# First feed forward group on the scaled residual, its norm applied to the products; later tokens normalised in the first output stage

## The chip, the cores and the metric

One Trainium2 chip, one core of it. The metric is the device time of one execution in microseconds (us), a median of several runs. The core's engines are TensorE (PE in the profile; PEld is its weight load), VectorE (DVE), ScalarE (ACT), GpSimd (POOL) and SyncE (SP); each works through its own list of instructions in order, and semaphores tie the lists together.

## What is computed

One inference step of a decoder layer for 256 prompt tokens and 8 sample tokens, 264 in all. Only the end of it matters here: the residual behind the cross attention is normalised, and goes through a gated feed forward net.

```
x = layer_norm(ALPHA * x + cross_attend(x), g, b)        # post_norm, the second of three
...
gu = h @ w1                                              # 2048 -> 2 * 5632
y  = (silu(gu[..., :D_FF]) * gu[..., D_FF:]) @ w2        # 5632 -> 2048
x  = layer_norm(ALPHA * x + y, g, b)                     # the third
```

## The kernel before

Activations lie features first: a tile of 128 features by 264 tokens is a chunk, and 16 chunks make up the 2048 features. All weights come as float32 tiles, 1 MB a unit, and every product is made of three float32r matmuls: high part of the weights times high part of the activations, high times low, low times high. A unit is one weight tile of 16 chunks, 48 matmuls into one PSUM bank. For each unit SyncE loads the tile into `raw` (two buffers), ScalarE casts it into the high part `wh` (L494), VectorE subtracts to get the low part `wl` (L499), and TensorE multiplies (L514 to L516). Each of these is issued a unit ahead, in `upper_next` and `lower_next`; the cast for a unit waits until the unit two before it is multiplied, since it takes over its buffer.

The stages around the change, with their units: xo, 4 units, is the output projection of the cross attention; its units fill four banks each, `M[:, 0:4]` and then `M[:, 4:6]` with both banks of `psum_g` in turn, and VectorE adds them onto the residual `xf` (L1793 to L1808). Then the second norm, `layer_norm(1)`: VectorE has added up the chunks and their squares while xo ran (L1798, L1803, L1813), TensorE multiplies the sums by ones to add over partitions (L2298 and the function of L2178), VectorE makes mean and variance (L1647 to L1656), ScalarE takes log and exp for 1/std (L1102, L1104), and then five groups of chunks go through four steps: VectorE subtracts the mean (L1660) and multiplies by 1/std (L1666), ScalarE applies gain and bias (L1110) and casts the high part `xh` (L1117), VectorE subtracts the low part `xl` (L1674).

The feed forward net has three groups of hidden features: w1a (32 units) and w2a (16), w1b and w2b, w1c and w2c. In a w1 stage even units are gates and odd units values: ScalarE takes silu of the gate's bank into `sg` (L1203), VectorE multiplies the value's bank by it into `gu`, and splits that into `gh` and `gl` (L1822 to L1827). A w2 stage adds its bank onto the residual `xf` (L1869). TensorE's unit 0 of w1a takes each group of chunks as the norm finishes it. In w1a VectorE also updates the recurrent state of the 8 sample tokens, three steps of 1024 wide per token (L1843, L1846, L1849), whose loads and stores POOL issues.

The order of work is the order in which the code of each engine is written; nothing schedules it. All waits are on semaphores that count up.

Of the kernel before, what the change touches and what calls it, by code (L numbers as in the profile page):

```python
# [26 lines left out]
F32 = mybir.dt.float32  # L27
F32R = mybir.dt.float32r
# [7 lines left out]
P = 128  # L36
# [97 lines left out]
def build(nc, a, o):  # L134

    ctx = ExitStack()
    with ctx:
# [22 lines left out]
        xh = sb("xh", [P, KC, T], F32R)  # L160
        xl = sb("xl", [P, KC, T], F32R)
# [186 lines left out]
        ub = sb("ub", [P, 2, H, P], stack=sF)  # L348
        sF.close()
# [71 lines left out]
        SUMS, SQUARES = (0, 16, 18, 34), (0, 16, 20, 36)  # L421
# [7 lines left out]

        l_pe = steps("l_pe", ["sum", "var"])  # L430
# [6 lines left out]
        x_pe = steps("x_pe", ["sc", "ss", "pt", "st", "v0", "out", "v1", "so", "half"])  # L437
        x_act = steps("x_act", ["exp", "sexp", "pt", "mv", "oh", "row0", "row1", "soh"])
        x_dve = steps("x_dve", ["qz", "mx", "smx", "rc", "src", "spn", "pn", "xpz", "mv", "ol", "row2", "row3", "sol", "half", "sum"])
        gh_done, gl_done = sem("gh_done"), sem("gl_done")  # L440
        y_ready, y_out = sem("y_ready"), sem("y_out")
# [114 lines left out]
        XH, XL = (lambda k: xh[:, k]), (lambda k: xl[:, k])  # L556

# [276 lines left out]
        def _(act):  # L834
# [264 lines left out]
            def layer_norm(i, before={}, after={}):  # L1099

                wait(act, l_dve, "vmax", i)
                nc.scalar.activation(rstd[:], rstd[:], ACT.Ln, bias=LN_EPS).then_inc(l_act.sem, 1)  # L1102
                wait(act, l_act, "log", i)
                nc.scalar.activation(rstd[:], rstd[:], ACT.Exp, scale=-0.5).then_inc(l_act.sem, 1)  # L1104
                for g, part in enumerate(ln_parts(i)):
                    if g in before:
                        before[g]()
                    wait(act, l_dve, f"n{g}", i)
# [7 lines left out]
                    wait(act, l_act, f"a{g}", i)  # L1116
# [62 lines left out]
            act.preload_act_table_set("natural_log_exp_and_others")  # L1179
            for u in range(4):  # L1180
# [3 lines left out]
                if u == 3:  # L1184
                    wait(act, x_dve, "half")
                    nc.scalar.activation(xt[:, 4:6], xf[:, 12:14], ACT.Square)
                    act.wait_ge(psum_free, 4 * turn + u + 3)
                    nc.scalar.activation(xt[:, 6:8], xf[:, 14:16], ACT.Square).then_inc(sq_made, 1)
                    continue
                act.wait_ge(psum_free, 4 * turn + u + 3)  # L1190
                nc.scalar.activation(xt[:, 4 * (u % 2):4 * (u % 2) + 4], xf[:, 4 * u:4 * u + 4],
                                     ACT.Square).then_inc(sq_made, 1)
            layer_norm(1)
            act.preload_act_table(ACT.Silu)
            for s1_, s2_, first, nk in GROUPS:
                turn, n = STAGES[s1_]
                with act.Fori(0, n) as i:
                    for u in range(4):
                        upper_next(act, i + turn, u)
                        if u % 2 == 0:  # L1200
                            unit_done(act, i + turn, u)
                            act.wait_ge(psum_free, i * 4 + (4 * turn + u + 2))
                            nc.scalar.activation(sg[:], psum_g[:, 0, 0:T], ACT.Silu).then_inc(psum_free, 1)  # L1203
# [16 lines left out]
        def _(dve):  # L1220
# [1179 lines left out]
```

## Time and profile before

| what | value |
|---|---|
| median of three runs | 1633.62 us (1633.57 to 1634.74) |
| the profiled execution, its own time | 1636.82 us |
| its span, first to last instruction | 1634.9 us |
| mean granted TensorE clock | 0.984 |
| TensorE busy | 1555.5 us, 95% of the span |
| VectorE busy | 889.7 us, 54% |
| ScalarE busy | 630.5 us, 39% |
| POOL busy | 189.4 us, 12% |

The rows further down come from the trace of that one execution. A row of the table by stretch gives each engine's busy time in that stretch. A row of a timeline gives start, duration, engine, line of the kernel, operation, output and inputs; the time in brackets is how long the engine stood idle before it, and what ended that. Durations of matmuls overlap each other, so a unit's time is read from the spacing of units, not from the sum of durations.

### The profile page before, as it was taken

How to read it: one execution, taken by the hardware profiler on the slowest of the kernel's cores; microseconds unless marked ns; L12 is line 12 of the kernel's file. 1: busy time of each engine (PE TensorE's matmuls, PEld its weight loads, DVE VectorE, ACT ScalarE, POOL GpSimd, SP SyncE). 2: the span in 40 equal slices, each digit the busy share in tenths (PEclk: the TensorE clock that was granted, in tenths of full speed). 3: DMA queues.
4: the chain of work that ended last, by engine and by line, in shares of the span. 5: the costliest groups of instructions: out<-in, count | busy, mean ns of one | idle time of the engine just before them, and what ended most of it. 6: DMA issues, size and time to landing. Idle time of an engine off the chain costs nothing.

```text
span 1634.9 us, 35903 instructions
## 1 busy us (share of the span) xinstructions
PE 1555.5 (95%) x14713; PEld 1507.2 (92%) x14713; DVE 889.7 (54%) x1001; ACT 630.5 (39%) x693; POOL 189.4 (12%) x290
## 2 busy tenths in 40 slices
PE   7999999999889879999979999999999999999996
PEld 6998999999888779997869999999999999999996
DVE  3444646557743345674386666544454544454566
ACT  3434342343423443454363333333333333333344
POOL 0000202021697401001001000000000000000000
PEclk9999999999999999999989999999999999999998
DMA  8488878785799958555626776555555555555453
GB/s 330 159 330 327 310 271 341 288 320 193 223 264 263 308 221 309 179 173 202 220 81 236 244 263 237 196 183 179 181 180 180 180 181 180 180 180 180 165 183 117
DMA packets 104416, 365.14 MB, mean 223 GB/s; under 512 B 14369, under 2 KB 48490, under 8 KB 77290
## 3 DMA queue, kind: packets, MB, share of 16 engines
q1 hardware_dynamic: 89682, 322.66, 56.5%
q0 software_dynamic: 12528, 37.24, 6.7%
q10 hardware_dynamic: 2096, 3.70, 0.7%
q8 instruction: 78, 1.28, 0.3%
q14 instruction: 32, 0.26, 0.0%
HBM read 353.27 MB, written 10.47 MB: 222 GB/s over the span
## 4 chain that ended last, share of the span: by engine, by line
PE 75%; issue 8%; DVE 5%; ACT 4%; DMA 3%; SPq 2%; POOL 2%; POOLq 1%; ACTq 0%; DVEq 0%
PE psum_g L514 22%; PE psum_g L515 21%; PE psum_g L516 21%; PE M L1930 3%; PE M L1945 3%; DVE wl L499 2%; ACT wh L494 2%; DMA raw<-w_in_t 1%; ACT xf L1110 1%; PE psum_g L2235 1%; POOL pj L586 1%; SPq L612 1%; SPq L654 1%; DMA raw<-w_out_t 1%; POOLq L586 1%
## 5 line engine op out<-in xcount | busy, mean ns | idle before, releaser
L514 PE MATMUL psum_g<-xh,wh 128*128 128x264 f32 x2640 | 776.9, 294 | 38.6 <-DVE wl L499 14.9
L515 PE MATMUL psum_g<-xl,wh 128*128 128x264 f32 x2640 | 755.6, 286 | 0.0
L516 PE MATMUL psum_g<-xh,wl 128*128 128x264 f32 x2640 | 754.6, 286 | 0.0
L499 DVE TENSOR_TENSOR wl<-raw,wh 128x2048 fp32r<-128x2048 f32 (+1 forms) x223 | 503.7, 2259 | 382.1 <-ACT wh L494 381.9
L514 PEld LDWEIGHTS psum_g<-xh,wh 128*128 128x128 f32 x2640 | 504.4, 191 | 54.8 <-issue 32.4
L494 ACT CAST wh<-raw 128x2048 fp32r<-128x2048 f32 (+1 forms) x223 | 418.2, 1875 | 331.4 <-PE psum_g L516 280.1
L515 PEld LDWEIGHTS psum_g<-xl,wh 128*128 128x128 f32 x2640 | 505.0, 191 | 3.4 <-issue 3.1
L516 PEld LDWEIGHTS psum_g<-xh,wl 128*128 128x128 f32 x2640 | 502.4, 190 | 0.0
L514 PE MATMUL psum_g<-gh,wh 128*128 128x264 f32 x704 | 200.3, 284 | 0.0
L516 PE MATMUL psum_g<-gh,wl 128*128 128x264 f32 x704 | 199.4, 283 | 0.0
L515 PE MATMUL psum_g<-gl,wh 128*128 128x264 f32 x704 | 199.4, 283 | 0.0
L514 PEld LDWEIGHTS psum_g<-gh,wh 128*128 128x128 f32 x704 | 132.5, 188 | 0.2
L515 PEld LDWEIGHTS psum_g<-gl,wh 128*128 128x128 f32 x704 | 132.6, 188 | 0.0
L516 PEld LDWEIGHTS psum_g<-gh,wl 128*128 128x128 f32 x704 | 132.0, 187 | 0.0
L1203 ACT ACTIVATE sg<-psum_g 128x264 f32<-128x264 f32 x44 | 17.3, 393 | 171.9 <-PE psum_g L516 171.9
L1930 PE MATMUL M<-kring,pj 128*32 128x128 f32 x1536 | 61.9, 274 | 2.5 <-DMA sraw<-cache_k_t 2.4
L1930 PEld LDWEIGHTS M<-kring,pj 128*32 128x32 f32 x1536 | 53.9, 110 | 8.1 <-issue 5.9
L1945 PE MATMUL M<-chain 128*128 128x128 f32 x448 | 60.5, 276 | 0.9 <-POOL chain L764 0.7
L1945 PEld LDWEIGHTS M<-chain 128*128 128x128 f32 x448 | 55.0, 191 | 2.6 <-issue 1.2
L586 POOL DMA_DIRECT2D pj<-cache_v x102 | 55.0, 540 | 10.8 <-issue 6.7
L764 POOL TENSOR_TENSOR chain<-chain,C 128x512 f32<-128x512 f32 x28 | 42.2, 1508 | 112.5 <-PE M L1945 70.1
L1097 ACT ACTIVATE xt<-xf 128x264 f32<-128x264 f32 x32 | 13.6, 426 | 99.6 <-DVE xf L1719 56.0
(388 smaller groups left out, 1303.6 us busy)
## 6 DMA issues: line engine op xcount, KB each, us to landing
raw<-w_t SPq DMA_DIRECT2D x88, 1024.0 KB, 4.8
raw<-w_in_t SPq DMA_DIRECT2D x55, 1024.0 KB, 7.6
kring<-cache_k_t SPq DMA_DIRECT2D x96, 512.0 KB, 4.8
sraw<-cache_k_t SPq DMA_DIRECT2D x32, 512.0 KB, 6.0
raw<-w_out_t SPq DMA_DIRECT2D x16, 1024.0 KB, 4.9
raw<-w2a_t SPq DMA_DIRECT2D x16, 1024.0 KB, 4.8
raw<-w2b_t SPq DMA_DIRECT2D x16, 1024.0 KB, 4.8
raw<-w2c_t SPq DMA_DIRECT2D x16, 768.0 KB, 4.3
```

The costliest lines, as they stand in the source:

```text
L494: nc.scalar.copy(wh[:, u % 2, 0:nk], raw[:, u % 2, 0:nk]).then_inc(hi_done, 1)
L499: eng.tensor_tensor(wl[:, u % 2, 0:nk], raw[:, u % 2, 0:nk], wh[:, u % 2, 0:nk].bitcast(F32), ALU.subtract).then_inc(raw_used, 1)
L514: nc.tensor.matmul(out, hi_w, x_hi(k), start=(k == order[0]), stop=False)
L515: nc.tensor.matmul(out, hi_w, x_lo(k), start=False, stop=False)
L516: last = nc.tensor.matmul(out, lo_w, x_hi(k), start=False, stop=(k == order[-1]))
L586: eng.dma_start(v_pages[s][:, t], a["cache_v"][0, ds(pages[6 * n_ + t], 1), :, h].rearrange("a t d -> t (a d)"))\
L612: _, pages = nc.values_load_multi_w_load_instructions(page_turns[j:j + 1], engines={mybir.EngineType.SP}, min_val=0, max_val=k_pages.shape ...
L654: sp.dma_start(state_half(b, s), a["state_dn"][0, b, 4 * s:4 * s + 4].rearrange("h d e -> d h e"))\
L764: nc.gpsimd.tensor_tensor(cm, at0, over(mask), ALU.mult).then_inc(b_pool.sem, 1)
L1203: nc.scalar.activation(sg[:], psum_g[:, 0, 0:T], ACT.Silu).then_inc(psum_free, 1)
L1930: last = nc.tensor.matmul(M[rows:rows + 32, pg // 4, (pg % 4) * P:(pg % 4 + 1) * P], qz[:, b + 4 * (p % 2), h], k_slot(m)[:, h * P:(h + 1) ...
L1945: last = nc.tensor.matmul(out(w), lhs(w), rhs(w), start=True, stop=True)
```

## The change

The second norm is no longer made ahead of w1a. With r the residual after xo, g and b the norm's gain and bias, the first layer's product for one hidden feature is W(g * (r - mean) / std + b) = (W(g r) - mean * Wg) / std + Wb. So w1a multiplies by the raw residual times gain. Two columns are added to its activations, which hold the gain and the bias of the chunk's features; the products of these two columns are Wg and Wb.

- `xh` and `xl` become 266 columns wide. The raw activations' first four chunks lie in a new tile `rx`, since `xh` and `xl` still hold xo's inputs there, the others in `xh` and `xl`.
- In xo, ScalarE scales each finished group of chunks into the high part and squares it (`raw_upper`, `raw_square`), VectorE makes the low part (`raw_lower`). The cast of the next weights comes ahead of these. The adding up of chunks and squares moves behind xo, between the weight subtractions of w1a's first units (`first_sum`, `other_sums`), into a single chunk each, and one matmul by ones for each follows units 2 and 3.
- The first eight units of w1a go to six banks in turn and are evicted once mean and 1/std are there.
- For each unit ScalarE copies the two columns out (`weight_sums`), VectorE adds minus mean times Wg to the bank and multiplies by 1/std (`evict`); silu gets Wb as its bias, and the value unit gets its Wb added as it is multiplied (`gated_pair`).
- In w2a each unit centres, scales, and splits one chunk of `xf` before it adds its bank: this is the residual, and the input of w1b and w1c.
- The state steps of the sample tokens move from w1a to w1b, and with them POOL's loads and stores, which wait for them.

The core of the diff:

```diff
-        xh = sb("xh", [P, KC, T], F32R)
-        xl = sb("xl", [P, KC, T], F32R)
+        xh_wide = sb("xh", [P, KC, T + 2], F32R)
+        xl_wide = sb("xl", [P, KC, T + 2], F32R)
+        xh, xl = xh_wide[:, :, 0:T], xl_wide[:, :, 0:T]
...
+        RH = lambda k: rx[:, 0, k] if k < 4 else xh_wide[:, k]
+        RL = lambda k: rx[:, 1, k] if k < 4 else xl_wide[:, k]
+        RAW_UNITS = 8
+        BANKS = [M[:, 2], M[:, 3], M[:, 4], M[:, 5], psum_g[:, 0], psum_g[:, 1], M[:, 2], M[:, 3]]
...
+            def raw_upper(chunks):
+                for k in chunks:
+                    ins = nc.scalar.activation(RH(k)[:, 0:T], xf[:, k], ACT.Copy, scale=ln_gb[:, 0, 1, k:k + 1])
+                ins.then_inc(r_act.sem, 1)
...
             for u in range(4):
                 upper_next(act, turn, u)
-                if u >= 2:
-                    act.wait_ge(sq_added, SUMS[1] + u - 1)
...
+                if u:
+                    act.wait_ge(psum_free, 4 * turn + u + 2)
+                    raw_upper(range(4 * u - 4, 4 * u))
+                    raw_square(u - 1)
+            wait(act, r_dve, "half")
+            raw_upper((12, 13))
+            turn, n = STAGES["w1a"]
+            upper_next(act, turn, 0)
+            act.wait_ge(psum_free, 4 * turn + 2)
+            raw_upper((14, 15))
+            raw_square(3)
...
+            def weight_sums(turn, u, pair, peeled):
+
+                unit_done(act, turn, u)
+                if not peeled:
+                    act.wait_ge(gu_done, pair - 1)
+                nc.scalar.copy(wgb[:, u], ffn_bank(u, peeled)[:, T:T + 2]).then_inc(wg_done, 1)
...
+            def raw_lower(chunks, name):
+                wait(dve, r_act, name)
+                for k in chunks:
+                    ins = nc.vector.scalar_tensor_tensor(RL(k)[:, 0:T], xf[:, k], ln_gb[:, 0, 1, k:k + 1],
+                                                         RH(k)[:, 0:T].bitcast(F32), ALU.mult, ALU.subtract)
+                ins.then_inc(r_dve.sem, 1)
...
+            lower_next(dve, turn, 3)
             wait(dve, x_pe, "half")
-            nc.vector.scalar_tensor_tensor(xf[:, 12:14], xf[:, 12:14], ALPHA, M[:, 4:6, 0:T], ALU.mult, ALU.add).then_inc(x_dve.sem, 1)
+            nc.vector.scalar_tensor_tensor(xf[:, 12:14], xf[:, 12:14], ALPHA, M[:, 4:6, 0:T], ALU.mult, ALU.add).then_inc(r_dve.sem, 1)
+            raw_lower(range(8, 12), "h2")
+            raw_lower((12, 13), "h3")
             unit_done(dve, turn, 3)
...
+            raw_lower((14, 15), "h4")
+            turn, n = STAGES["w1a"]
+            lower_next(dve, turn, 0)
...
+            def evict(turn, u, unit_, pair, peeled):
...
+                nc.vector.scalar_tensor_tensor(tw[:, h], mean[:], wgb[:, u, 0:1], ffn_bank(u, peeled)[:, 0:T], ALU.mult,
+                                               ALU.add).then_inc(psum_free, 1)
+                dve.wait_ge(psum_free, turn * 4 + (u + 3))
+                nc.vector.tensor_tensor(tw[:, h], tw[:, h], rstd[:], ALU.mult).then_inc(fx_done, 1)
...
+                            if s2_ == "w2a":
+                                nc.vector.tensor_tensor(m, m, mean[:], ALU.add).then_inc(ctr_done, 1)
+                                dve.wait_ge(ctr_done, i * 4 + (u + 1))
+                                nc.vector.tensor_tensor(m, m, rstd[:], ALU.mult).then_inc(scl_done, 1)
...
+            def raw_ready(k):
+                if k == 0:
+                    wait(pe, r_dve, "gb")
+                    wait(pe, r_dve, "l2")
+                elif k in (12, 14):
+                    wait(pe, r_dve, f"l{k // 2 - 3}")
...
-                        unit(pe, i + turn, u, XH, XL)
+                        unit(pe, i + turn, u, RH if raw_ else XH, RL if raw_ else XL, width=T + 2 if raw_ else T)
```

How it moves VectorE's list between the last unit of xo and w1a (a row is line, operation, output and inputs, width). Before, from the eviction of xo's last unit on:

```order
L1806 SCALAR_TENSOR_TENSOR xf<-xf,M 128x528
L1808 SCALAR_TENSOR_TENSOR xf<-xf,psum_g 128x528
L1813 TENSOR_TENSOR xt<-xt,xf 128x1056
L499 TENSOR_TENSOR wl<-raw,wh 128x2048
L1647 TENSOR_SCALAR mean<-M 128x264
L1649 TENSOR_TENSOR acc<-mean 128x264
L1653 SCALAR_TENSOR_TENSOR rstd<-M,acc 128x264
L1656 TENSOR_SCALAR rstd<-rstd 128x264
L1660 TENSOR_TENSOR xf<-xf,mean 128x528 x2
L1666 TENSOR_TENSOR xf<-xf,rstd 128x528 x2
```

And after, from the eviction of xo's unit 2 (L1883) on:

```order
L1883 SCALAR_TENSOR_TENSOR xf<-xf,M 128x1056
L510 TENSOR_TENSOR wl<-raw,wh 128x2048
L1887 SCALAR_TENSOR_TENSOR xf<-xf,M 128x528
L1865 SCALAR_TENSOR_TENSOR xl<-xf,ln_gb,xh 128x264 x6
L1891 SCALAR_TENSOR_TENSOR xf<-xf,psum_g 128x528
L1865 SCALAR_TENSOR_TENSOR xl<-xf,ln_gb,xh 128x264 x2
L510 TENSOR_TENSOR wl<-raw,wh 128x2048
L1898 TENSOR_TENSOR fsum<-xf 128x1056
L510 TENSOR_TENSOR wl<-raw,wh 128x2048
L1904 TENSOR_TENSOR fsum<-fsum,xf 128x1056 x2
```

The weights of w1a's unit 0 are subtracted ahead of the last eviction instead of behind it, the raw low parts stand where the statistics and the norm stood, and the sums lie behind the weights of unit 1.

VectorE's list in the loop of w1a, an odd unit, before (register steps and waits of the loop are rows of their own):

```order
L1822 TENSOR_TENSOR gu<-sg,psum_g 128x264
L1823 REGISTER_ALU
L1824 ISA
L1824 TENSOR_SCALAR gh<-gu 128x264
L1827 REGISTER_ALU
L1827 TENSOR_TENSOR gl<-gu,gh 128x264
L1846 ISA
L1846 TENSOR_TENSOR ub<-ub,C 128x1024
L498 REGISTER_ALU
L499 TENSOR_TENSOR wl<-raw,wh 128x2048
```

And after:

```order
L1916 SCALAR_TENSOR_TENSOR tw<-mean,wgb,psum_g 128x264
L1919 TENSOR_TENSOR tw<-tw,rstd 128x264
L1925 REGISTER_ALU
L1927 SCALAR_TENSOR_TENSOR gu<-tw,wgb,sg 128x264
L1929 ISA
L1929 TENSOR_SCALAR gh<-gu 128x264
L1932 REGISTER_ALU
L1932 TENSOR_TENSOR gl<-gu,gh 128x264
L509 REGISTER_ALU
L510 TENSOR_TENSOR wl<-raw,wh 128x2048
```

Two steps of 264 come ahead of `gu`, and the state step of 1024 between `gl` and the next weights is gone.

ScalarE's list in xo, before, from the cast of unit 1's weights on:

```order
L494 CAST wh<-raw 128x2048
L1191 ACTIVATE xt<-xf 128x1056
L494 CAST wh<-raw 128x2048
L1191 ACTIVATE xt<-xf 128x1056
L494 CAST wh<-raw 128x2048
```

And after, with the casts of units 1 and 2 in the first row:

```order
L505 CAST wh<-raw 128x2048 x2
L1201 ACTIVATE rx<-xf,ln_gb 128x264 x4
L1205 ACTIVATE xt<-xf 128x1056
L505 CAST wh<-raw 128x2048
L1201 ACTIVATE xh<-xf,ln_gb 128x264 x4
```

The cast of a unit's weights no longer stands behind the square of the unit before last.

## Rows read from the trace of the kernel before

**Rows 1.** By stretch: window, length, busy PE, PEld, DVE, ACT, POOL, clock, DMA.
```profile
815.00:829.00 14.00, 12.82 (x104) 12.40 (x103) 11.87 (x10) 6.44 (x5) 0.00 (x0) 1.00 0.44 151
...
829.00:835.00 6.00, 5.63 (x27) 4.43 (x25) 4.97 (x5) 0.65 (x1) 0.00 (x0) 1.00 0.11 15
...
835.00:841.00 6.00, 0.57 (x3) 0.33 (x2) 5.53 (x9) 3.74 (x8) 0.00 (x0) 0.96 0.40 161
...
841.00:856.00 15.00, 10.22 (x48) 9.40 (x47) 11.24 (x10) 13.23 (x19) 0.00 (x0) 0.56 0.01 1
...
900.00:1000.00 100.00, 100.00 (x830) 100.00 (x829) 64.70 (x55) 35.00 (x26) 9.35 (x12) 1.00 0.73 256
```

**Rows 2.** Timeline of TensorE, xo to w1a: first matmuls after an idle time.
```profile
816.75 0.39 PE L514 MATMUL M<-xh,wh 128*128 128x264 f32 x1 [0.77 <-DVE wl L499]
...
831.45 2.05 PE L2298 MATMUL M<-xt,C 128*128 128x264 f32 x8 [0.36 <-DVE xt L1813]
...
840.71 0.56 PE L514 MATMUL psum_g<-xh,wh 128*128 128x264 f32 x1 [5.42 <-DVE xl L1674]
...
848.49 0.59 PE L514 MATMUL psum_g<-xh,wh 128*128 128x264 f32 x1 [4.40 <-DVE xl L1674]
...
856.90 0.39 PE L514 MATMUL psum_g<-xh,wh 128*128 128x264 f32 x1 [1.23 <-DVE wl L499]
```

**Rows 3.** Waits of TensorE, 800 to 900 us: total, times, longest.
```profile
PE M L514 <- DVE wl L499: 1.2, 2, 0.8
```

**Rows 4.** Timeline of VectorE at the end of xo: evictions.
```profile
823.10 1.25 DVE L1793 SCALAR_TENSOR_TENSOR xf<-xf,M 128x1056 f32<-128x1056 f32 x1
...
826.74 0.70 DVE L1806 SCALAR_TENSOR_TENSOR xf<-xf,M 128x528 f32<-128x528 f32 x1
...
829.35 0.70 DVE L1808 SCALAR_TENSOR_TENSOR xf<-xf,psum_g 128x528 f32<-128x528 f32 x1 [1.91 <-PE psum_g L516]
```

**Rows 5.** Timeline of ScalarE: a cast, four gains, two gates.
```profile
825.43 1.90 ACT L494 CAST wh<-raw 128x2048 fp32r<-128x2048 f32 x1
...
844.88 2.10 ACT L1110 ACTIVATE xf<-xf,ln_gb 128x264 f32<-128x264 f32 x4
...
880.49 0.39 ACT L1203 ACTIVATE sg<-psum_g 128x264 f32<-128x264 f32 x1 [3.97 <-PE psum_g L516]
...
892.08 0.39 ACT L1203 ACTIVATE sg<-psum_g 128x264 f32<-128x264 f32 x1 [3.96 <-PE psum_g L516]
```

**Rows 6.** Timeline of VectorE, an odd unit in w1a's loop.
```profile
886.38 0.43 DVE L1822 TENSOR_TENSOR gu<-sg,psum_g 128x264 f32<-128x264 f32 x1 [1.30 <-PE psum_g L516]
886.96 0.30 DVE L1824 TENSOR_SCALAR gh<-gu 128x264 f32 x1
887.38 0.43 DVE L1827 TENSOR_TENSOR gl<-gu,gh 128x264 f32 x1
887.73 1.22 DVE L1846 TENSOR_TENSOR ub<-ub,C 128x1024 f32<-128x1024 f32 x1
888.86 2.29 DVE L499 TENSOR_TENSOR wl<-raw,wh 128x2048 fp32r<-128x2048 f32 x1
```

**Rows 7.** Groups of matmuls by shape: count, busy us, mean ns, idle before.
```profile
L515 PE MATMUL psum_g<-xl,wh 128*128 128x264 f32 x2640 | 755.6, 286 | 0.0
...
L516 PE MATMUL psum_g<-gh,wl 128*128 128x264 f32 x704 | 199.4, 283 | 0.0
...
L516 PE MATMUL psum_g<-mem_h,wl 128*128 128x256 f32 x64 | 18.0, 281 | 0.0
...
L2235 PE MATMUL psum_g<-wh,mem_l 128*128 128x512 f32 x32 | 10.0, 394 | 0.0
```

**Rows 8.** Two lines by themselves: duration ns, shortest, median, longest.
```profile
L1306 DVE SCALAR_TENSOR_TENSOR kv<-pj,conv_w,kv x72: 481/484/1580, 85.3 to 398.0; 128x255 f32<-128x255 f32 x24, 128x254 f32<-128x254 f32 x24, 128x253 f32<-128x253 f32 x24
...
L1176 ACT CAST xh<-M x1: 186/186/186, 802.1 to 802.1; 128x32 fp32r<-128x32 f32 x1
```

More of the change, by code:

```diff
@@ L428, in ln_parts @@
             return Y_PARTS if i == 2 else LN_PARTS
+        ROUND = (0, None, 1)
         l_pe = steps("l_pe", ["sum", "var"])
@@ L1180, in _ @@
+            nc.scalar.copy(rx[:, 0, :, T:T + 2], gb_columns[:, 0:4])
+            nc.scalar.copy(xh_wide[:, 4:KC, T:T + 2], gb_columns[:, 4:KC]).then_inc(r_act.sem, 1)
             for u in range(4):
                 upper_next(act, turn, u)
-                if u >= 2:
-                    act.wait_ge(sq_added, SUMS[1] + u - 1)
[L1184 to L1188, printed above, removed]
-                    continue
@@ new lines, in gate @@
+            def gate(slot, unit_, pair, first):
+                act.wait_ge(fx_done, unit_ + 1)
+                if not first:
+                    act.wait_ge(gu_done, pair)
+                nc.scalar.activation(sg[:], tw[:, 0], ACT.Silu, bias=wgb[:, slot, 1:2]).then_inc(sg_done, 1)
+            for u in range(RAW_UNITS):
+                if u:
+                    upper_next(act, turn + u // 4, u % 4)
+                if u == 4:
+                    wait(act, r_dve, "vmax")
+                    nc.scalar.activation(rstd[:], rstd[:], ACT.Ln, bias=LN_EPS).then_inc(r_act.sem, 1)
+                    wait(act, r_act, "log")
+                    nc.scalar.activation(rstd[:], rstd[:], ACT.Exp, scale=-0.5).then_inc(r_act.sem, 1)
+                    act.preload_act_table(ACT.Silu)
+                if u >= 4:
+                    gate(2 * u - 8, 2 * u - 8, u - 4, u == 4)
+                weight_sums(turn, u, u // 2, True)
@@ L1678, in layer_norm @@
                 centre(1)
-                wait(dve, l_act, "rstd", i)
+                wait(dve, l_act, "rstd", ROUND[i])
                 scale(0)
@@ new lines, in _ @@
+            wait(dve, r_act, "rstd")
+            for u in range(RAW_UNITS):
+                if u == 6:
+                    evict(turn, u, u, u // 2, True)
+                    lower_next(dve, turn + 1, 3)
+                    continue
+                if u == 3 or u == 5:
+                    evict(turn, u, u, u // 2, True)
+                    lower_next(dve, turn + 1, u // 2)
+                else:
+                    evict(turn, u, u, u // 2, True)
+                if u % 2:
+                    gated_pair(u, u, u // 2, u // 2)
@@ L2291, in _ @@
                 last.then_inc(mm_done, 1)
-            at = lambda x, k: [x[:, k + c] for c in range(4)]
-            pe.wait_ge(sq_added, SUMS[2])
-            for j, x in enumerate(at(xt, 12)):
-                nc.tensor.matmul(M[:, 1, 0:T], ones, x, start=(j == 0), stop=False)
-            wait(pe, x_dve, "sum")
-            for j, x in enumerate(at(xt, 8)):
-                last = nc.tensor.matmul(M[:, 0, 0:T], ones, x, start=(j == 0), stop=(j == 3))
-            last.then_inc(l_pe.sem, 1)
```

234 lines of the change are left out of this document (164 added, 70 removed).

## The prediction

> **What bounds the kernel now.** I read the table by stretch first [rows 1]. Between 900 and 1000 us TensorE is busy for all 100 us at full clock: the first feed forward group (w1a), like the groups behind it, runs at TensorE's own pace. 829 to 856 us is different. TensorE is busy 0.57 of the 6 us from 835, and 10.2 of the 15 us from 841, there at a granted clock of 0.56, which is mostly the lower level, 1.2 GHz. TensorE's timeline tells why [rows 2]: the last unit of the cross attention's output stage (xo) is over at 829.3, the statistics' matmuls follow, then TensorE sits 5.42 us until the first `xl` chunk is there, runs 12 chunks in fits, sits another 4.40 us, and starts unit 1 of w1a only at 856.90. All of this is the second norm: 16 chunks centred, scaled, given gain and bias and split in two, on VectorE and ScalarE in turn. So the question is where unit 1 starts afterwards, and what the new way costs later on.
>
> The pace: ScalarE's `sg` of two even units stand 11.59 us apart [rows 5], so a unit of 48 matmuls lasts 5.80 us and a matmul 0.121 us.
>
> **The change, part by part.** I lay the new order out on the old trace's clock.
>
> *End of xo.* ScalarE squared a finished unit before it cast the next weights; TensorE waited twice for them, 1.2 us in all [rows 3]. Now the cast comes first. Unit 1 of xo ended at 815.98 (816.75 less 0.77 idle [rows 2]); two units of 5.80 follow without a gap, so xo ends at 827.6.
>
> *Start of w1a.* Its first matmul waits for `l2`, the low parts of chunks 0 to 11. On VectorE this stands behind: unit 2's four banks (821.8 + 1.25 as in [rows 4] = 823.1); the low half of w1a's first weights, which needs ScalarE's cast (821.9 + 1.90 [rows 5] = 823.8, + 0.1 handoff, + 2.29 [rows 6] = 826.2); two more banks (0.70 [rows 4], 826.9); four low chunks. One of these is a scalar_tensor_tensor with a scalar per partition; the trace's like, 255 wide, takes 0.48 [rows 8], and back to back VectorE's steps overlap by 0.08, as its 1.22 us `ub` step and the subtraction behind it do (0.09 [rows 6]); so 0.40 each, 1.6 together: 828.5. The ScalarE side (four scaled copies, 2.10 for four like them [rows 5]) is done by 826. TensorE thus idles 0.9 us and unit 0 runs from 828.5 to 834.4. Its chunks 14 and 15 come by 832.0 (cast of the second weights to 830.0, two scaled copies to 831.0, two low parts) and are wanted at 828.5 + 42 x 0.121 = 833.6. The second weights' low half ends at 832.0 - 0.1 + 2.29 = 834.2, wanted at 834.4: just in time. **Unit 1 starts at 834.4 instead of 856.90: 22.5 us gained.** No idle of this size precedes it, so I expect the clock to stay up; the old trace kept full clock through xo's gap of 0.77 [rows 1, 2].
>
> *Statistics.* The sums and squares now lie behind unit 0, among four weight subtractions. A sum over 16 chunks is three steps of 1.25, one of 0.70 and one of 0.43 [rows 4, 6]. From 834.2 VectorE does: a first step, 835.4; weights of unit 2 (their cast follows unit 0's end, 836.5), 838.9; the other four steps, 842.7; weights of unit 3, 844.9; the squares' five steps, 849.9; weights of unit 4, 852.2. TensorE wants the last at 834.4 + 3 x 5.84 + 0.5 = 852.4: no wait, and nothing to spare. Four steps of 0.43 for mean and variance, 853.9; weights of unit 5 (cast 854.3), 856.7; then unit 0's eviction. Six banks are free before any norm is needed, and unit 6 wants bank 0 again at 864.1: freed at 857, it holds up nothing. Two matmuls of ones stand between units, at 2.05 us for eight [rows 2]: **0.5 us**.
>
> *Two more columns* (gain and bias) on 32 x 48 = 1536 matmuls. From 264 to 512 columns a matmul grows from 283 to 394 ns, 0.45 per column; from 256 to 264 only 0.25 [rows 7]. So 0.8 to **1.4 us**; I take the wider span, since its ends are further apart than a row's scatter.
>
> *Eviction in the loop.* After an odd unit VectorE used to do `gu`, `gh`, `gl`, a state step and the low weights: 886.38 to 891.15 [rows 6], and TensorE never waited. Now: ScalarE's copy of two columns (0.19, as its 32 wide copy [rows 8]), a handoff of 0.1, then `tw` 0.48, times rstd 0.43, `gu` 0.48, `gh` 0.30, `gl` 0.43, with 0.05 to 0.16 between dependent steps: 3.0 us after the unit's end. The low weights then end at 5.3 of the 5.8 us: 0.5 to spare, cost 0. The state steps (3.7 us per sample) and their DMAs on POOL's queue move to w1b, which has the order that w1a had, so they lie behind the same 5.8 us units. With that cover gone in some unit the cost would be its overrun, once a pair.
>
> *Later groups' tokens.* Each w2a unit gets three 0.43 us steps on VectorE, one of them behind two on ScalarE (some 0.55 and 0.4 [rows 5]). VectorE goes from 2.7 to 4.0 us of 5.8, ScalarE from 1.9 to 2.9; all is done before the unit ends. Cost 0. w1b's wait for the last low chunk lies inside w2a's last unit: 0.
>
> *Wider rows.* `xh` and `xl` go from 264 to 266 columns for every stage, so each second chunk starts 8 bytes off a multiple of 16. No row shows such a start. With rows of 1024 and 1056 bytes the matmuls differ by their columns alone [rows 7]; I take 0 and keep the rest as rivals.
>
> Sum: 22.5 - 0.5 - 1.4 = 20.6 us. The profiled execution took 1636.8 us with a span of 1634.9; the median, 1633.6, lies 1.3 below that span, a difference that belongs to no stage. Taken off the median: **1613.0 us**.
>
> **Rivals.** *VectorE sets the pace in w1a.* The spare 0.5 us is small against five handoffs per pair. For: each dependent pair in the loop already shows up to 0.16 between its steps [rows 6]. If a handoff costs 0.3 instead of 0.15, the chain grows by 0.75 and a pair overruns by 0.25; 16 pairs make 4 us: 1617. If one step a pair is stretched as the slowest 255 wide one was (1.58 instead of 0.48 [rows 8]), it is 1.1 - 0.5 = 0.6 a pair, 9.6 us: 1622.6. Against: no step of w1a's loop in the old trace is stretched [rows 6].
>
> *A row that starts off a multiple of 16 costs one piece more.* From 256 to 264 columns, 32 bytes, a matmul grew by 2 ns, 1 ns per 16 bytes. Half of the 2640 x 3 = 7920 matmuls that read `xh` or `xl` would take 1 ns more: 4.0 us, 1617. The Trainium skill, page "SBUF — State Buffer", section "Specifications (TRN2)", says that SBUF is read in lines of 16 bytes and that each crossing to a new line pays a penalty; that speaks against the wider rows and would make it this sum. The trace has no row that starts in mid line.
>
> *The wider rows slow every read, and it ends slower.* The place is all 7920 matmuls, the price what the rows of `xl` already lie above those of `gh`, 286 against 283 ns [rows 7]: 3 ns x 7920 = 24 us, so 1637. From 20.6 / 7920 = 2.6 ns per matmul it decides. Against: in w1a's window itself both are alike, and the 3 ns come from stretches at the lower clock.
>
> *It does not do what it says: the wait moves.* Unit 0 needs only raw chunks, but six banks of product wait for the norm. If the statistics came 7 us late (bank 0 freed at 864 instead of 857), unit 6 would wait; to lose all 20 us they would have to come at 884, with TensorE's clock falling again. VectorE's queue in that stretch has no wait for anything that late. About 1632.
>
> **How the numbers follow.** The forecast, 1611 to 1616 with the column price and the start of unit 0 (each 1 us late is 1 us lost) in it, 0.76. VectorE as the bound 0.10, a penalty per row 0.06, slower by wide rows 0.05, the wait moved 0.03. The range reaches up through the first two rivals and down to 23.5 us of gain, where TensorE starts w1a at once and columns cost little: 1610 to 1622.5. A measurement of this kernel can tell about 0.2% (3.3 us) from no change: faster 0.92, within 0.2% 0.03, slower 0.05.
>
> **What would show it.** Right: no norm steps between xo and w1a; w1a's unit 0 within some 1 us of xo's end; granted clock at full from 806 us on to the end of the feed forward; two even units of w1a 11.7 us apart; ScalarE's casts of the later groups' tokens inside w2a. Wrong: TensorE idle in front of every odd or even unit of w1a, released by `wl` (VectorE the bound); matmuls of q, a and b, which the change does not touch otherwise, longer than before (rows); a wait for `psum_free` or for the ones matmuls near unit 2, 3 or 6; state steps in w1b that hold up its weights.

## The result, and the profile after

The changed kernel takes 1625.88 us in the median (five runs, 1624.23 to 1631.01) against 1634.74 for the kernel before (five runs, 1633.57 to 1635.69). The ratio is 0.9947, 95% interval 0.9934 to 0.9961: 8.9 us between the medians, where 20.6 were forecast. The profiled execution took 1624.23 us with a span of 1622.3 (before: 1636.82 and 1634.9).

Table by stretch of the kernel after (window, length, busy TensorE with its matmuls, its weight loads, VectorE, ScalarE, POOL, granted clock, DMA share, GB/s); it answers to [rows 1]:

```profile
829.00:835.00 6.00, 6.00 (x51) 6.00 (x50) 4.38 (x5) 2.86 (x5) 0.00 (x0) 1.00 0.27 79
835.00:841.00 6.00, 6.00 (x50) 6.00 (x50) 4.88 (x4) 2.04 (x3) 0.00 (x0) 1.00 0.62 220
841.00:856.00 15.00, 15.00 (x121) 14.87 (x120) 13.49 (x14) 6.59 (x8) 0.00 (x0) 1.00 0.53 187
900.00:1000.00 100.00, 100.00 (x812) 100.00 (x812) 65.15 (x78) 38.06 (x42) 0.00 (x0) 1.00 0.52 178
1150.00:1250.00 100.00, 100.00 (x817) 100.00 (x816) 63.22 (x56) 34.95 (x26) 10.25 (x13) 1.00 0.69 239
```

The hole is gone. From 829 to 856 us TensorE was busy 16.4 of 27 us before, at a clock of down to 0.56; now it is busy throughout, at full clock. But look at the counts in brackets. In the fourth row TensorE is busy for all 100 us, as before, and starts 812 matmuls where [rows 1] has 830. The fifth row lies in the second group (w1b), whose matmuls are 264 columns wide in both kernels. The same window of the kernel before:

```profile
1150.00:1250.00 100.00, 100.00 (x830) 100.00 (x829) 51.18 (x45) 34.74 (x25) 0.00 (x0) 1.00 0.52 179
```

817 against 830: no wait, same shape, same clock, and each matmul takes 1.6% longer. That is where a part of the gain went; how much, the ledger below tells.

TensorE's timeline and its waits from 800 to 1110 us (engine, what waits, for whom: total, times, longest) in the kernel after; they answer to [rows 2, 3]:

```profile
827.83 0.36 PE L525 MATMUL M<-rx,wh 128*128 128x266 f32 x1 [0.87 <-DVE xl L1865]
...
833.84 0.29 PE L525 MATMUL M<-rx,wh 128*128 128x266 f32 x1
```

```profile
PE M L2448 <- DVE C L1856: 1.2, 1, 1.2
PE M L525 <- DVE xl L1865: 0.9, 1, 0.9
PE M L525 <- DVE xl L1858: 0.5, 1, 0.5
PE psum_g L525 <- DVE wl L510: 0.2, 1, 0.2
```

Unit 0 of w1a starts after 0.87 us of idle time, unit 1 at 833.84. The other entries are short: nothing in this part waits as it did for 5.42 and 4.40 us before.

VectorE in the kernel after: the statistics with the first late eviction, then an odd unit of the loop with the even unit's step behind it (answers to [rows 6]):

```profile
851.36 0.43 DVE L1947 TENSOR_SCALAR mean<-M 128x264 f32<-128x264 f32 x1
...
852.80 0.43 DVE L1952 SCALAR_TENSOR_TENSOR rstd<-M,acc 128x264 f32<-128x264 f32 x1 [0.55 <-PE M L2483]
...
856.50 0.48 DVE L1916 SCALAR_TENSOR_TENSOR tw<-mean,wgb,M 128x264 f32<-128x264 f32 x1
...
888.49 0.49 DVE L1916 SCALAR_TENSOR_TENSOR tw<-mean,wgb,psum_g 128x264 f32<-128x264 f32 x1 [1.57 <-ACT wgb L1229]
889.01 0.43 DVE L1919 TENSOR_TENSOR tw<-tw,rstd 128x264 f32<-128x264 f32 x1
889.64 0.49 DVE L1927 SCALAR_TENSOR_TENSOR gu<-tw,wgb,sg 128x264 f32<-128x264 f32 x1 [0.19 <-DVE tw L1919]
890.29 0.30 DVE L1929 TENSOR_SCALAR gh<-gu 128x264 f32 x1 [0.16 <-DVE gu L1927]
890.72 0.43 DVE L1932 TENSOR_TENSOR gl<-gu,gh 128x264 f32 x1
891.07 2.29 DVE L510 TENSOR_TENSOR wl<-raw,wh 128x2048 fp32r<-128x2048 f32 x1
894.41 0.49 DVE L1916 SCALAR_TENSOR_TENSOR tw<-mean,wgb,psum_g 128x264 f32<-128x264 f32 x1 [1.06 <-ACT wgb L1229]
```

**The ledger.** VectorE subtracts once per unit to make the low half of the weights (`wl`). These steps can be counted through the whole program, 227 in either kernel, so the same step stands for the same place. Between such steps, after less before: from the weights of xo's unit 1 to those of w1a's unit 2, 29.53 less 52.57, **-23.0 us**; the rest of w1a, 173.54 less 169.97, **+3.6**; w2a +0.6; w1b, 194.66 less 191.76, **+2.9**; w2b +0.1; w1c +2.1; w2c +0.2. Together -13.6 us from there on (a stretch begins and ends within a unit of the group that it is named for). Ahead of xo the traces scatter: the weights of xo's unit 1 come at 805.5 in the trace of before, at 806.5 and 807.1 in two of the kernel after, and anywhere from 802.4 to 808.8 in the traces below, so whole times of single runs are worth some 3 us and I read causes from stretches behind that point. From w1a's unit 2 to the last weights of w2c the kernel before needs 753.1 us, the kernel after 762.6: **9.5 us given back**.

Not all of the -23.0 is the change's. Where xo starts, first in the kernel before, then in the kernel after:

```profile
803.00:815.00 12.00, 12.00 (x89) 12.00 (x88) 4.14 (x3) 5.36 (x4) 1.21 (x2) 0.86 0.79 263
...
800.00:815.00 15.00, 13.26 (x146) 12.91 (x136) 9.32 (x13) 9.02 (x14) 2.89 (x4) 1.00 0.67 216
```

In the trace of before the granted clock was 0.50 between 804 and 806 us, the lower level of 1.2 GHz, and xo's matmuls started 0.22 us apart until 806.4, 0.12 from there on. Its first unit took 7.44 us, against 5.94 in the kernel after, with the same two waits of TensorE ahead of it (1.23 and 0.50 us). Three of the kernels below that are made from before took 5.91 to 5.95, so this is a matter of the one trace: 1.5 us of the -23.0 are the clock's, and without them -12.1 us are left of the -13.6.

Within the groups a unit of 48 matmuls takes, from the spacing of the same steps over 20 units of w1a and 28 of w1b, 5.800 us in both before, 5.926 (w1a) and 5.893 (w1b) after. In w2a and w2b, which read `gh` and `gl`, it is 5.80 in both kernels: these rows were not widened. Two such steps of w1b in VectorE's timeline that are 24 units apart, before and after, 139.20 us (5.800 a unit) and 141.44 us (5.893):

```profile
1155.05 2.29 DVE L499 TENSOR_TENSOR wl<-raw,wh 128x2048 fp32r<-128x2048 f32 x1 [0.42 <-ACT wh L494]
...
1294.25 2.29 DVE L499 TENSOR_TENSOR wl<-raw,wh 128x2048 fp32r<-128x2048 f32 x1 [0.41 <-ACT wh L494]
```

```profile
1137.56 2.29 DVE L510 TENSOR_TENSOR wl<-raw,wh 128x2048 fp32r<-128x2048 f32 x1 [0.28 <-ACT wh L505]
...
1279.00 2.29 DVE L510 TENSOR_TENSOR wl<-raw,wh 128x2048 fp32r<-128x2048 f32 x1 [0.41 <-ACT wh L505]
```

### The profile page after: what moved, and what is told of

Read it like the earlier page. It is cut to its first block, busy times and chain, and to the rows that moved or that the text cites. A ratio compares the mean times of both kernels' runs of the same rounds, so it can differ in the third digit from the quotient of the medians.

```text
span 1622.3 us, 36189 instructions
## 1 busy us (share of the span) xinstructions
PE 1555.7 (96%) x14693; PEld 1508.0 (93%) x14693; DVE 932.6 (57%) x1121; ACT 645.5 (40%) x753; POOL 189.6 (12%) x290
## 4 chain that ended last, share of the span: by engine, by line
PE 76%; issue 8%; DVE 4%; ACT 4%; DMA 3%; POOL 2%; SPq 2%; POOLq 1%; ACTq 0%; DVEq 0%
PE psum_g L525 21%; PE psum_g L526 21%; PE psum_g L527 21%; PE M L2099 3%; PE M L2114 3%; DVE wl L510 2%; ACT wh L505 2%; DMA raw<-w_in_t 1%; PE M L525 1%; PE M L526 1%; PE M L527 1%; PE psum_g L2404 1%; DMA raw<-w_out_t 1%; POOL pj L604 1%; SPq L672 1%
## 5 line engine op out<-in xcount | busy, mean ns | idle before, releaser
L525 PE MATMUL psum_g<-xh,wh 128*128 128x264 f32 (+1 forms) x2440 | 718.4, 294 | 27.7 <-DVE wl L510 13.3
L526 PE MATMUL psum_g<-xl,wh 128*128 128x264 f32 (+1 forms) x2440 | 700.9, 287 | 0.0
L527 PE MATMUL psum_g<-xh,wl 128*128 128x264 f32 (+1 forms) x2440 | 697.5, 286 | 0.0
L525 PEld LDWEIGHTS psum_g<-xh,wh 128*128 128x128 f32 x2440 | 463.5, 190 | 43.1 <-issue 26.0
L526 PEld LDWEIGHTS psum_g<-xl,wh 128*128 128x128 f32 x2440 | 464.4, 190 | 3.4 <-issue 3.2
L527 PEld LDWEIGHTS psum_g<-xh,wl 128*128 128x128 f32 x2440 | 463.1, 190 | 0.0
L845 POOL DMA_DIRECT2D out_dn_sample<-state x8 | 7.2, 904 | 447.7 <-DVE state L2010 447.7
L1265 ACT ACTIVATE sg<-psum_g 128x264 f32<-128x264 f32 x28 | 11.0, 393 | 113.8 <-PE psum_g L527 113.8
```

The lines of the kernel that those rows point to most:

```text
L525: nc.tensor.matmul(out, hi_w, x_hi(k), start=(k == order[0]), stop=False)
L526: nc.tensor.matmul(out, hi_w, x_lo(k), start=False, stop=False)
L527: last = nc.tensor.matmul(out, lo_w, x_hi(k), start=False, stop=(k == order[-1]))
```

## The experiments

Theory A: the rows of `xh` and `xl`, now 1064 B apart, start off their old places, and TensorE reads such rows more slowly. Rivals: any distance but 1056 B does it (B); the rows are harmless, and other parts of the change make units longer (C).

### The rows alone

In the kernel before:

```diff
-        xh = sb("xh", [P, KC, T], F32R)
-        xl = sb("xl", [P, KC, T], F32R)
+        xh = sb("xh", [P, KC, T + 2], F32R)[:, :, 0:T]
+        xl = sb("xl", [P, KC, T + 2], F32R)[:, :, 0:T]
```

> The kernel before, with nothing changed but the distance from one row of xh and xl to the next: 266 columns (1064 B) in place of 264 (1056 B), the two columns more never read. Theory A (row starts): a matmul whose moving row starts 8 B off a multiple of 16 takes longer, and at 1064 B every second row does. In the kernel after, a unit of w1b takes 5.893 us where it took 5.800 before, so 0.093 us a unit, 1.94 ns a matmul. Here w1a, w1b and w1c, some 87 units with TensorE busy throughout, should go to 5.89 us a unit, +8.1 us, and the stages ahead of xo +1.0 us as in the kernel after: +9 us, ratio 1.0055 (1.004 to 1.007). Theory B (row distance): the same, any distance but 1056 B costs this. Theory C (the rows cost nothing, the longer units of w1b and w1c come from another part of the change): units at 5.80 us, ratio 1.000.

Measured: ratio 1.008 (1.0061 to 1.010), 1647.36 against 1635.37 us. The same two stretches by the table:

```profile
900.00:1000.00 100.00, 100.00 (x817) 100.00 (x816) 63.13 (x54) 34.52 (x26) 9.33 (x12) 1.00 0.72 252
1150.00:1250.00 100.00, 100.00 (x816) 100.00 (x816) 48.27 (x41) 34.93 (x26) 0.00 (x0) 1.00 0.51 177
```

817 and 816 matmuls in place of 830. A unit takes 5.893 us in w1a and in w1b, within 2 ns what w1b takes in the kernel after, and w1a's unit 2 to the last of w2c 761.1 us: 8.0 of the 9.5 us given back are in a kernel that differs from before by nothing but this. Theory C falls. The whole time rose by more than the +9 expected, 12 us between the medians. The two profiled executions, 1644.46 and 1636.82 us, differ by 7.6 only, so no trace shows where the other 4 lie, and I don't explain them.

### All rows off by 8 bytes, at the old distance

```diff
-        xh = sb("xh", [P, KC, T], F32R)
+        xh = sb("xh", [P, KC * T + 8], F32R)[:, 2:2 + KC * T].rearrange("p (k n) -> p k n", k=KC)
```

and `xl` likewise.

> The kernel before, rows of xh and xl 1056 B apart as before, but the whole of both arrays moved by 8 B, so that every row, not every second one, starts 8 B off a multiple of 16. Theory A (row starts): twice the price of 1064 B rows, 0.186 us a unit (5.986 us), 87 units 16.2 us and 2 us ahead of xo: +18 us, ratio 1.011 (1.008 to 1.014). Theory B (row distance): ratio 1.000, units at 5.80 us. Theory C: ratio 1.000.

```profile
900.00:1000.00 100.00, 100.00 (x810) 100.00 (x809) 62.65 (x56) 34.72 (x25) 10.76 (x14) 1.00 0.70 244
1150.00:1250.00 100.00, 100.00 (x810) 100.00 (x808) 48.27 (x41) 33.55 (x27) 0.00 (x0) 1.00 0.52 175
```

Ratio 1.0117 (1.0097 to 1.0138); units 5.947 us. The distance is the old one, the start is not: theory B falls as the cause, it is where a row starts. One such matmul costs 0.147 / 48 = 3.06 ns, less than the 3.9 that theory A wanted (twice the average at 1064 B).

### All rows off by 16 bytes

The same edit with 4 in place of 2.

> The kernel before, rows 1056 B apart, both arrays moved by 16 B: all rows start on a multiple of 16, half of them no longer on a multiple of 32 or 64 as they were. Theory of the pieces of 16 B: units at 5.80 us, no change. If the 0.020 us that 1072 B rows still cost in w1b comes from rows that start 16 B off a multiple of 32: all rows do here (16 and 48 off 64), 5.84 us a unit, 87 units +3.5 us.

```profile
900.00:1000.00 100.00, 100.00 (x826) 100.00 (x826) 63.85 (x55) 34.98 (x26) 9.33 (x12) 1.00 0.70 251
1150.00:1250.00 100.00, 100.00 (x824) 100.00 (x823) 50.50 (x45) 34.67 (x25) 0.00 (x0) 1.00 0.54 179
```

One run, 1638.26 us. Units 5.827 us in w1a, 5.840 in w1b: a start 16 B off a multiple of 32 costs too, 0.6 to 0.8 ns a matmul. This kernel and the one with all rows off by 8 B differ in nothing but where the rows start, so the start alone takes a unit from 5.83 to 5.947 us. With 3.06 and 0.83 ns the rows 1064 B apart can be added up: their starts are 0, 8, 16 and 24 B off a multiple of 32 in turn (the arrays themselves begin on one), (0 + 3.06 + 0.83 + 3.06) / 4 = 1.74 ns on average, where 1.94 was measured. Rows 1072 B apart, 0 and 16 off in turn, should cost 0.42, or 5.820 us a unit.

### The kernel after with rows back on multiples of 16

```diff
-        xh_wide = sb("xh", [P, KC, T + 2], F32R)
-        xl_wide = sb("xl", [P, KC, T + 2], F32R)
+        xh_room = sb("xh", [P, KC, T + 4], F32R)
+        xl_room = sb("xl", [P, KC, T + 4], F32R)
+        xh_wide, xl_wide = xh_room[:, :, 0:T + 2], xl_room[:, :, 0:T + 2]
...
-        rx = sb("rx", [P, 2, 4, T + 2], F32R, sF)
+        rx = sb("rx", [P, 2, 4, T + 4], F32R, sF)[:, :, :, 0:T + 2]
```

> The kernel after with rows of xh, xl and rx 268 columns (1072 B) apart, so that every row starts on a multiple of 16 B again; four small arrays of the attention stages are moved into acc to make room. Theory A (row starts): units of w1b and w1c back to 5.80 us, units of w1a at 5.80 to 5.84 us (the two columns more), the 1.0 us ahead of xo gone: 8.5 to 9.5 us below the kernel after, ratio to the kernel before 0.989 (0.988 to 0.990). Theory B (row distance): units of w1b at 5.89 us or longer, ratio 0.995 as the kernel after. Theory C: as the kernel after, 0.995.

```profile
900.00:1000.00 100.00, 100.00 (x808) 100.00 (x808) 64.38 (x78) 38.04 (x42) 0.00 (x0) 1.00 0.53 178
1150.00:1250.00 100.00, 100.00 (x827) 100.00 (x826) 64.46 (x56) 35.01 (x26) 10.35 (x13) 1.00 0.69 244
```

Ratio 0.9926 (0.9906 to 0.9946), 1622.10 us. Less than half of the 8.5 to 9.5 us expected came: 759.4 us from w1a's unit 2 to the last of w2c, 3.2 below the kernel after. The 1.0 us ahead of xo did not come back either (the weights of xo's unit 1 at 806.7). w1b is back at 827 matmuls and 5.820 us a unit, as added up above. w1a is not: 808 matmuls, 5.953 us, more than the 5.926 at 1064 B. A row of 266 columns is 66 and a half pieces of 16 B, so it breaks a piece at its end even where its start is in place; whether that is the cause is asked below.

### A wait moved from chunk 0 to chunk 8

```diff
-                    wait(pe, r_dve, "l2")
+                    wait(pe, r_dve, "l1")
+                elif k == 8:
+                    wait(pe, r_dve, "l2")
```

on top of the kernel with 1072 B rows.

> The kernel with 1072 B rows, and the first unit of w1a waits for the lower parts of chunks 8 to 11 at chunk 8 in place of chunk 0 (at chunk 0 for those of chunks 4 to 7). In the kernel after TensorE idles 0.87 us there for the lower part of chunks 8 to 11. If that wait is what holds the unit, it starts up to 0.9 us earlier and all behind it moves with it: 0.4 to 0.9 us below the kernel with 1072 B rows, ratio 0.9885. If the next units are held by the weight split on VectorE (which stands behind the same steps), 0.

TensorE's timeline at units 0 and 1 of w1a:

```profile
828.74 0.28 PE L527 MATMUL M<-rx,wh 128*128 128x266 f32 x1
...
835.24 0.39 PE L527 MATMUL M<-rx,wh 128*128 128x266 f32 x1 [0.41 <-DVE wl L512]
```

1622.08 against 1622.10 us. The 0.9 us ahead of unit 0 are gone, and unit 1 now waits 0.41 us for its weights' low half, so the weights' split on VectorE is late next. What is won at most, some 0.5 us, can't be seen in the time. In this one trace xo itself took 1.4 us longer than in the kernel it was made from: the granted clock was 0.72 from 803.9 to 810 us, where the other trace has 1.00. So times behind it are not to be compared one by one.

### How wide the row is, and where it lies

These kernels have the 1072 B rows, but for the kernel after itself and one made from before. First, 268 columns in w1a (67 whole pieces), the gamma and beta pair written twice:

```diff
-                products(pe, ffn_bank(u, True)[:, 0:T + 2], u % 2, lambda w, s, k: w[:, s, k], RH, RL, KC,
+                products(pe, ffn_bank(u, True)[:, 0:T + 4], u % 2, lambda w, s, k: w[:, s, k], RH, RL, KC,
...
-                        unit(pe, i + turn, u, RH if raw_ else XH, RL if raw_ else XL, width=T + 2 if raw_ else T)
+                        unit(pe, i + turn, u, RH if raw_ else XH, RL if raw_ else XL, width=T + 4 if raw_ else T)
```

> The kernel with 1072 B rows, w1a's matmuls 268 columns wide in place of 266 (the gamma and beta pair stands in the row twice), so that a row is 67 whole pieces of 16 B. Measured so far, units of 48 matmuls: 264 wide 5.800 us at 1056 B, 5.893 at 1064 B, 5.947 when all rows start 8 B off, 5.820 at 1072 B (w1b); 266 wide 5.926 at 1064 B, 5.953 at 1072 B. Theory of the pieces (a matmul pays for each piece of 16 B that its row touches, whole or not; 66 of them at 264 aligned columns, 67 in every 266 wide row): 5.953 us as at 266, same time as the 1072 B kernel, ratio 0.9926. Theory of the broken piece (only a piece that the row does not use whole costs): two or four whole columns at 0.417 ns each, 5.820 + 0.080 = 5.900 us, 1.5 us faster.

```profile
900.00:1000.00 100.00, 100.00 (x811) 100.00 (x811) 64.60 (x77) 37.43 (x43) 0.00 (x0) 1.00 0.51 173
```

Units of 5.933 us, between the 5.900 of the broken piece and the 5.953 of the pieces: neither theory has it right. Wider by two useless columns, it is none the slower; 1620.64 us against 1624.71 of the kernel after, measured beside it.

> The kernel after once more, beside the kernels with 1072 B rows on one chip: ratio to before 0.9947 as already seen, and 3 to 4 us above the 1072 B kernel in the same call's fast runs. Units 5.926 us in w1a, 5.893 to 5.906 in w1b.

The kernel after: ratio 0.9927 (0.9898 to 0.9955), units 5.927 and 5.893, 762.6 us from w1a's unit 2 to the last of w2c, as in its first trace. The medians, 1624.71 against 1637.55, are 12.8 us apart here, 8.9 the first time: the same two kernels, so a gain read from medians is worth some 4 us either way.

Next the same rows with w1a's matmuls only 264 wide. This kernel leaves out the products of gain and bias, so w1a's outputs lack their correction. The lines on the width:

```diff
-                products(pe, ffn_bank(u, True)[:, 0:T + 2], u % 2, lambda w, s, k: w[:, s, k], RH, RL, KC,
+                products(pe, ffn_bank(u, True)[:, 0:T], u % 2, lambda w, s, k: w[:, s, k], RH, RL, KC,
...
-                        unit(pe, i + turn, u, RH if raw_ else XH, RL if raw_ else XL, width=T + 2 if raw_ else T)
+                        unit(pe, i + turn, u, RH if raw_ else XH, RL if raw_ else XL, width=T)
```

> The kernel with 1072 B rows, w1a's matmuls 264 wide: the gamma and beta columns are left out of the products, and ScalarE copies two other columns of the bank in their place, so the correction of the first group's outputs is left out. Theory of the pieces and theory of the broken piece: units of w1a at 5.82 us, 32 units 0.133 us shorter, 4.2 us below the 1072 B kernel, ratio 0.990. If the longer units of w1a come from the gate's chain on VectorE and ScalarE instead, they stay at 5.953 us, ratio 0.9926.

```profile
900.00:1000.00 100.00, 100.00 (x820) 100.00 (x819) 64.71 (x77) 38.37 (x44) 0.00 (x0) 1.00 0.51 176
```

5.873 us a unit: two columns less take 0.080 us off a unit, 1.67 ns a matmul, where the prediction had 0.52 to 0.91. But the unit does not come down to w1b's 5.820. Ratio 0.9883 (0.9854 to 0.9912). Two kernels ask where these 0.053 us are, one run each. The first reads chunks 0 to 3 in the loop from `xh` and `xl`, where other rows stand, so it leaves out w1a's own inputs of these chunks as well (the line against the kernel before this one):

```diff
-                        unit(pe, i + turn, u, RH if raw_ else XH, RL if raw_ else XL, width=T)
+                        unit(pe, i + turn, u, XH, XL, width=T)
```

> The kernel with 1072 B rows and 264 wide matmuls in w1a, and in w1a's loop chunks 0 to 3 are read from xh and xl in place of rx: the loop's units multiply wrong rows for these four chunks, and the correction of the first group's outputs is left out as before. At 264 wide a unit of w1a took 5.873 us where one of w1b took 5.820, at the same row distance, with no wait of TensorE in it. If the extra 0.053 us comes from rx (where it lies, or the step between two arrays within a unit): 5.820 us here, 28 units 1.5 us shorter. If it comes from the other engines' work in w1a (the two passes of VectorE and the copy of ScalarE that a unit has there): 5.87 us as before, or at most a quarter less (a quarter of the matmuls read rx).

```profile
900.00:1000.00 100.00, 100.00 (x827) 100.00 (x826) 65.81 (x76) 38.51 (x43) 0.00 (x0) 1.00 0.54 179
```

5.820 us, 827 matmuls, the same as w1b, with VectorE and ScalarE as busy as they were. So it came with the reading of `rx`, not with the other engines; whether `rx` itself is slow or the step between two pairs of arrays within a unit, this does not tell. The second kernel asks the same from the other side, in the kernel before:

```diff
+                        nc.vector.tensor_tensor(tw[:, 8 * s + 2 * u], mean[:], mean[:], ALU.mult)
+                        nc.vector.tensor_tensor(tw[:, 8 * s + 2 * u + 1], mean[:], mean[:], ALU.mult)
```

> The kernel before, with two passes more on VectorE in each unit of w1a's loop (128x264, SBUF to SBUF, results not used), about as many as the kernel after has there. TensorE has no wait in this loop before (5.800 us a unit) and VectorE has room for 0.9 us more. If other engines' traffic to SBUF slows TensorE's reads: units of w1a at 5.83 to 5.87 us, 28 units +0.8 to +2 us. If not: 5.800 us, time as before.

```profile
900.00:1000.00 100.00, 100.00 (x823) 99.38 (x822) 74.68 (x89) 34.96 (x26) 9.33 (x12) 1.00 0.72 251
```

The count falls to 823 here too, and alone it would look like a slower read. But the weight loads are busy 99.38 us, not 100, and in TensorE's timeline matmuls start 120.8 ns apart as before except at the start of every fourth unit, the one whose low weights stand behind the sample state's `ub` step and come 0.2 us late. That is a wait for VectorE, not slower reading: more traffic of VectorE left the matmuls' pace alone. It also shows that "room for 0.9 us" was too much for that one unit of four.

Last, `rx` is given the attention's output, so that w1a reads `xh` and `xl` for all chunks, 268 wide:

```diff
-        RH = lambda k: rx[:, 0, k] if k < 4 else xh_wide[:, k]
-        RL = lambda k: rx[:, 1, k] if k < 4 else xl_wide[:, k]
+        RH = lambda k: xh_wide[:, k]
+        RL = lambda k: xl_wide[:, k]
```

> The kernel with 1072 B rows and w1a 268 columns wide, and the use of rx turned round: the attention's output of chunks 0 to 3 (read in xo alone) goes into rx, the first group's operand stands in xh and xl for all 16 chunks, so that w1a reads no rx. Reading xh and xl in place of rx took a unit of w1a at 264 columns from 5.873 to 5.820 us. If reading rx is slow wherever it is read: w1a's units 5.88 us in place of 5.933, 30 units 1.5 us shorter, xo (192 matmuls that now all read rx) up to 0.8 us longer, in sum 0.7 to 1.5 us below the 268 wide kernel, ratio to before 0.990. If it was not rx but the step between two pairs of arrays in one unit: w1a 5.88 us, xo unchanged, 1.5 us. If neither: 5.933 us, no difference.

> The 268 wide kernel with 1072 B rows again, beside its variant with rx turned round, on one chip: w1a's units 5.933 us, ratio to before 0.991.

```profile
900.00:1000.00 100.00, 100.00 (x810) 100.00 (x809) 64.51 (x76) 37.27 (x42) 0.00 (x0) 1.00 0.50 171
```

5.943 us a unit: the third outcome, no gain from w1a. What `rx` costs at 264 columns does not come on top at 268: the prices of width and array are not terms that add. 1619.59 against 1620.79 us for the kernel with `rx` as it was, ratios 0.9912 (0.9897 to 0.9927) and 0.9911 (0.9898 to 0.9925): no difference. From w1a's unit 2 to the last of w2c they take 759.1 and 758.8 us, 3.5 to 3.8 below the kernel after. Their ratios are, with 0.9908 of the first 268 wide measurement, the lowest of the versions that leave nothing out, but the intervals of the versions with 1072 B rows overlap.

All units side by side, 48 matmuls each:

| kernel | start of a row | w1a: columns, us | w1b (264 columns), us |
|---|---|---|---|
| before | 1056 B apart | 264, 5.800 | 5.800 |
| before, all off by 16 B | 1056 B apart | 264, 5.827 | 5.840 |
| before, wide rows | 1064 B apart | 264, 5.893 | 5.893 |
| before, all off by 8 B | 1056 B apart | 264, 5.947 | 5.947 |
| after | 1064 B apart | 266, 5.926 | 5.893 |
| after, aligned | 1072 B apart | 266, 5.953 | 5.820 |
| after, aligned | 1072 B apart | 268, 5.933 | 5.820 |
| the same, no `rx` in w1a | 1072 B apart | 268, 5.943 | 5.820 |
| after, aligned, gain and bias left out | 1072 B apart | 264, 5.873 | 5.820 |
| the same, no `rx` in the loop | 1072 B apart | 264, 5.820 | 5.820 |

## Why the prediction was wrong

**The start of w1a: right.** Unit 1 was to start at 834.4 and starts at 833.84, after 0.87 us of idle time in front of unit 0 (0.9 predicted) and with the clock at 1.00 in every stretch. Counted from xo's first matmul and without the 1.5 us of the lower clock, that is 30.3 us predicted and 30.50 measured (from 803.34), against 52.8 before: 22.3 us gained, where 22.5 were predicted. The -23.0 of the ledger is as near as that by luck. Without the clock it is -21.5, since it ends at the weights of unit 2, and VectorE now starts these 2.2 us behind unit 1's start, 1.2 before. The rival that the wait only moves falls.

**Statistics: right in place, small.** Unit 0's eviction starts at 856.50 (856.7 predicted). The matmuls of ones behind units 2 and 3, with what they push back, cost some 0.4 us each time by the spacing of the matmuls around them, 0.9 for 0.5.

**Eviction in the loop: right.** From the step at 888.49 VectorE goes on to the low weights at 891.07, which end at 893.36, 0.7 us ahead of the next unit (0.5 predicted), and TensorE has no wait in the loop. "VectorE sets the pace" (1617 to 1622.6) falls.

**Two more columns: right at 1064 B, by luck.** 5.926 less 5.893 us, on 32 units 1.1 us (0.8 to 1.4 predicted). On aligned rows two columns cost 0.080 us a unit with `rx` in both, or 2.6 us: the price by column that [rows 7] gave is half of that.

**Later groups' tokens: not quite 0.** w2a is 0.6 us longer in the ledger. TensorE waits 0.2 us (the last line of its waits above), which by the spacing of its matmuls costs w2a 0.47, for the weights of the second unit, which VectorE starts at 1022.30 only, behind w1a's last gate and the first two normalising steps:

```profile
1020.02 0.50 DVE L1927 SCALAR_TENSOR_TENSOR gu<-tw,wgb,sg 128x264 f32<-128x264 f32 x1 [0.19 <-DVE tw L1919]
...
1021.48 0.43 DVE L2041 TENSOR_TENSOR xf<-xf,mean 128x264 f32 x1
1021.95 0.44 DVE L2043 TENSOR_TENSOR xf<-xf,rstd 128x264 f32 x1
1022.30 2.29 DVE L510 TENSOR_TENSOR wl<-raw,wh 128x2048 fp32r<-128x2048 f32 x1
```

The prediction costed a w2a unit in the steady state and not the first one, which still carries w1a's tail.

**Wider rows: the step that failed.** "No row shows such a start. [...] I take 0" is the term: 8.0 us in place of 0, measured alone in the kernel before. The mechanism stood among the rivals, with 4.0 us at 1 ns for every second matmul; the runs give 1.94 ns for every matmul, three to four times as much for each row off a multiple of 16. The price was taken from a step of 32 B in width between rows that all start in place, which holds nothing on a start out of place. The other rival, every read slower by 3 ns and 24 us in all, had the price half again too high and the place too wide: of its 7920 matmuls those ahead of xo moved the weights of xo's unit 1 by 1.0 us in this trace, less than the traces scatter. They did become slower, which the prediction had named as the sign of this: VectorE's low weights of three units of stage a stand 7.893 us apart before (from 82.72 to 106.40 us) and 7.987 after (from 81.88 to 105.84), the same 0.09 as in w1b. But TensorE waits for others in many places there, and little of it shows in the time. With 22.5 - 0.5 - 1.4 and 8.0 the sum is 12.6, against 12.1 in the traces from xo on without the clock's 1.5, and 8.9 and 12.8 in the medians of the two measurements. The Trainium skill, page "SBUF — State Buffer", section "Specifications (TRN2)", says that each crossing to a new 16 byte line pays a penalty. The direction agrees with rows that start 8 B off (3.06 ns a matmul); that a start 16 B off a multiple of 32 costs as well (0.6 to 0.8 ns) is not in it, and here the measurement decides. The prediction named this rule and gave it a chance of 0.06; being a rule that spoke against the change and one for which the trace had no row, it should have set the forecast's lower gain, not a rival's.

**The range.** 1625.88 lies 3.4 us above 1622.5. That end came from VectorE as the bound; the row price went into it with 4 us, the cheap one of the two rivals, though the nearest rows allowed 4 to 24.

## What to carry to other kernels

A matmul stream that never waits still has a price per row: see where each row of the moving operand starts before an array is widened by a few columns, and pad to a distance that keeps the old alignment even if nobody reads the padding. Whether such a stream slowed shows in no wait and hardly in a duration, but in the number of matmuls in a stretch in which TensorE is busy throughout. And a term that the trace has no row for should not go into the sum as zero when it multiplies thousands of instructions.

## What was not expected of the hardware

At 264 columns and full clock a matmul with its weight load takes 120.8 ns when its rows start on multiples of 32 B, 121.3 when half of them start 16 B off, 122.8 at 1064 B apart and 123.9 when all start 8 B off. Rows of 266 or 268 columns took 123.5 to 124.0 ns at 1064 and 1072 B apart alike: the prices of start and width do not add, they end near the same 3 ns. Reading a quarter of the rows from another array (`rx`), aligned like the rest, cost 1.1 ns a matmul at 264 columns (one run) and could not be seen at 268. Why it does stays open, and so does why 266 and 268 columns cost what they do.
